# Gate matrices of an expert layer by one float32r product a token, the gate split into two halves side by side

**Profile.** How to read it: one execution, slowest core, us unless ns; L and a number is a source line. 1 busy time by engine, 2 the same in 40 slices (tenths; PEclk the granted TensorE clock), 3 DMA queues, 4 the chain that set the end, 5 groups by cost and what they waited for, 6 DMA issues and landing times.

```text
span 2130.6 us, 28870 instructions
## 1 busy us (share of the span) xinstructions
PE 2110.1 (99%) x10536; PEld 1830.4 (86%) x10536; DVE 1444.4 (68%) x2711; ACT 853.4 (40%) x1295; POOL 1027.8 (48%) x574
## 2 busy tenths in 40 slices
PE   9999999999999999999999999999999999999999
PEld 7767888888777877899999999999998888888887
DVE  7973311110146995369998777778758899999997
ACT  5445422222353454343334444444433333333332
POOL 0303344444333434345567888888853444444441
PEclk9999999999999999999999999999999999999999
DMA  7202444444342222344347899998889999999996
GB/s 250 70 11 81 118 126 112 128 119 116 93 133 70 89 78 80 99 126 120 118 152 235 255 297 298 303 292 261 261 302 359 369 381 376 366 380 374 374 369 235
DMA packets 241656, 446.24 MB, mean 209 GB/s; under 512 B 102595, under 2 KB 152172, under 8 KB 241388
## 3 DMA queue, kind: packets, MB, share of 16 engines
q1 hardware_dynamic: 152992, 301.11, 42.5%
q0 software_dynamic: 55488, 134.83, 19.4%
q10 hardware_dynamic: 33036, 8.46, 1.9%
HBM read 401.38 MB, written 44.51 MB: 209 GB/s over the span
## 4 chain that ended last, share of the span: by engine, by line
PE 87%; DVE 5%; ACT 2%; DMA 1%; issue 1%; DVEq 0%; SPq 0%; ACTq 0%
PE bank L478 27%; PE bank L482 27%; PE bank L481 27%; PE bank L990 3%; PE bank L690 1%; DVE m L2146 1%; DMA wraw<-in_peer_u 1%; PE bank L962 1%; PE bank L678 1%; DVE xn L2147 0%; PE bank L899 0%; DVE isc L2147 0%; PE bank L530 0%; ACT sc L1369 0%; DVE vga L2185 0%
## 5 line engine op out<-in xcount | busy, mean ns | idle before, releaser
L1189 POOL TENSOR_TENSOR WL<-wraw,WH 128x1024 fp32r<-128x1024 f32 x172 | 439.9, 2560 | 695.3 <-ACT WH L1240 695.3
L1240 ACT ACTIVATE WH<-wraw 128x1024 fp32r<-128x1024 f32 x411 | 434.9, 1060 | 601.7 <-PE bank L478 472.7
L478 PE MATMUL bank<-XH,WH 128*128 128x384 f32 (+2 forms) x1840 | 663.9, 361 | 4.3 <-DVE WL L2465 3.5
L482 PE MATMUL bank<-XH,WL 128*128 128x384 f32 (+2 forms) x1840 | 653.1, 355 | 0.0
L481 PE MATMUL bank<-XL,WH 128*128 128x384 f32 (+2 forms) x1840 | 652.7, 355 | 0.0
L478 PEld LDWEIGHTS bank<-XH,WH 128*128 128x128 f32 x1840 | 346.7, 188 | 37.2 <-issue 5.3
L481 PEld LDWEIGHTS bank<-XL,WH 128*128 128x128 f32 x1840 | 346.7, 188 | 29.6 <-issue 1.0
L482 PEld LDWEIGHTS bank<-XH,WL 128*128 128x128 f32 x1840 | 346.1, 188 | 29.6
L2465 DVE TENSOR_TENSOR WL<-wraw,WH 128x1024 fp32r<-128x1024 f32 x239 | 292.0, 1222 | 81.5 <-ACT WH L1240 80.9
L478 PE MATMUL bank<-WH,GH 128*128 128x512 f32 x768 | 298.8, 389 | 0.0
L481 PE MATMUL bank<-WL,GH 128*128 128x512 f32 x768 | 298.8, 389 | 0.0
(11 more groups left out here) (324 smaller groups left out, 2552.3 us busy)
## 6 DMA issues: line engine op xcount, KB each, us to landing
wraw<-in_peer_u SPq DMA_DIRECT2D x128, 512.0 KB, 4.9
wraw<-in_peer_v SPq DMA_DIRECT2D x128, 512.0 KB, 7.1
activations<-ac SPq DMA_DIRECT2D x122, 192.0 KB, 3.9
ar<-activations SPq DMA_DIRECT2D x122, 192.0 KB, 4.8
gr<-gate_matrices SPq DMA_DIRECT2D x124, 128.0 KB, 6.1
wraw<-in_w_gate SPq DMA_DIRECT2D x22, 512.0 KB, 3.6
wraw<-in_w_up SPq DMA_DIRECT2D x22, 512.0 KB, 3.5
wraw<-in_w_down SPq DMA_DIRECT2D x22, 512.0 KB, 3.6
```

The lines of the kernel that those rows point to most:

```text
L478: mm = pe.matmul(out, wh, xh, start=first, stop=False)
L482: return pe.matmul(out, wl, xh, start=False, stop=last)
L1189: pool.tensor_tensor(WL[:, u % NW, 0:m], wraw[:, u % NR, 0:m], WH[:, u % NW, 0:m].bitcast(F32), ALU.subtract).then_inc(s("w_lo"), 1)
L1240: act.activation(WH[:, u % NW, 0:k * n], wraw[:, u % NR, 0:k * n], ACT.Copy).then_inc(s("w_hi"), 1)
```

**Timings so far.**

| what | before |
|---|---|
| time, median of 3 | 2128.17 us (2127.6 to 2128.94) |
| the profiled execution: its own time, its span | 2132.32 us, 2130.6 us |
| busy over the span: PE, DVE, ACT, POOL | 99%, 68%, 40%, 48% |
| busy in the gate stretch, 1153 to 1562 us (409 us): PE, DVE, ACT, POOL | 409.00, 317.86, 192.04, 343.43 us |
| granted clock in the gate stretch | 1.00 |
| low half of an expert's weights on VectorE (L2465) | 1222 ns |
| accumulator read behind each row on VectorE (L2476) | 81 ns |
| gelu of 128x384 out of PSUM on ScalarE (L1684) | 490 ns |

**Computes.**

```python
best, pos = lax.top_k(cand, PEER_TOPK)
expert = jnp.take_along_axis(cand_idx, pos, axis=-1)
gate = jax.nn.softmax(best, axis=-1)
...
def blk(args):
    xb, eb, gb = args
    ub = u_tab[eb]
    vb = v_tab[eb]
    a = jax.nn.gelu(jnp.einsum('td,ted->te', xb, ub, preferred_element_type=jnp.float32))
    return jnp.einsum('te,ted->td', (gb * a).astype(vb.dtype), vb)
```

**Modification.** TensorE's product per token is now float32r with 256 columns instead of float32 with 128: the second operand holds the one-hot matrix weighed by the gate's high half beside the same weighed by its low half. ScalarE weighs (eight small activations for four tokens) and no longer copies the result; VectorE no longer multiplies the gates in, and sums the two halves out of PSUM into `Gs`. Four tokens take two PSUM banks instead of one, and the ring of one-hots has two places instead of four.

```diff
--- before.py
+++ after.py
@@ -56,7 +56,7 @@
 NGT = TD // GTOK
 NGSTAY = 2
 TSTAY = TD - NGSTAY * GTOK
-NQ = 4
+NQ = 2
 NAC = 3
 NAG = 4
 NGA = 3
@@ -415,7 +415,7 @@
             hot = sb("hot", [P, 2, 2 * NT, SEL, SEL], F32, sc)
             sel = sb("sel", [P, 3, NT, HS], F32, sc)
             bsum = sb("bsum", [P, NT * PH], F32, sc)
-        ijcol, gcol = sq, rt
+        ijcol, ghigh = sq, rt
         iota16 = iota128[:, 0:SEL]
         gd = nc.dram_tensor("gate_matrices", (NEXP, P, TSTAY), F32).ap()
         ad = nc.dram_tensor("activations", (NEXP, P, TD), F32).ap()
@@ -428,7 +428,8 @@
 
         with ExitStack() as sc:
             Gs = sb("Gs", [P, 2, NEXP, GTOK], F32, sc)
-            hots = sb("hots", [P, NQ, 2, TOK4, P], F32, sc)
+            hots = sb("hots", [P, NQ, 2, TOK4, P], F32R, sc)
+            weighted = sb("weighted", [P, NQ, TOK4, 2, P], F32R, sc)
 
         gathered = y[:, :, :].rearrange("p (r a) n -> p r (a n)", r=NGATHER)
         gain_row = xn[:, :, :].rearrange("p a n -> p (a n)")
@@ -983,13 +984,15 @@
                             full(mm, "sel", t)
                     tile(("u", x), ("a", x), tokens=TD)
                     for four in fours_of(x):
-                        out = take("gm", four)
-                        pe.wait_ge(s("hots_made"), four - FIRST_FOUR + 1)
                         q = four % NQ
-                        for r in range(TOK4):
-                            mm = pe.matmul(out[:, r * P:(r + 1) * P], hots[:, q, 1, r, :], hots[:, q, 0, r, :],
-                                           start=True, stop=True)
-                        full(mm, "gm", four)
+                        pe.wait_ge(s("hots_weighed"), four - FIRST_FOUR + 1)
+                        for pair in range(2):
+                            out = take("gm", four, pair)
+                            for r in range(2):
+                                both = weighted[:, q, 2 * pair + r, :, :].rearrange("p a n -> p (a n)")
+                                mm = pe.matmul(out[:, 2 * r * P:2 * (r + 1) * P], hots[:, q, 1, 2 * pair + r, :], both,
+                                               start=True, stop=True)
+                            full(mm, "gm", four, pair)
 
             def down():
                 outs = {}
@@ -1143,7 +1146,7 @@
                             store_activation(x - NAC)
                         if x == LOAD_AT:
                             for four in range(NFOUR - NQ, NFOUR):
-                                wait_full(sp, ("gm", four))
+                                wait_full(sp, ("gm", four, 1))
                         if x >= LOAD_AT and (x - LOAD_AT) % 2 == 0:
                             load_weighing((x - LOAD_AT) // 2)
             loaded = NAG
@@ -1215,7 +1218,7 @@
                 if scattered_until(row) == HS > scattered_until(row - 1):
                     pool.wait_ge(s("scattered"), 16 * HS)
                     for four in range(NFOUR - NQ, NFOUR):
-                        wait_full(pool, ("gm", four))
+                        wait_full(pool, ("gm", four, 1))
                     for tt in range(TSCAT // GTOK, NGT - NGSTAY):
                         pool.wait_ge(s(f"g_out{tt}"), 16)
                     for n in range(NAG):
@@ -1692,7 +1695,8 @@
                             tok = slice(t * P, (t + 1) * P)
                             act.activation(ijcol[:, 0, tok], src[:, 0:P], ACT.Copy)
                             act.activation(ijcol[:, 1, tok], src[:, P:2 * P], ACT.Copy)
-                            act.activation(gcol[:, tok], src[:, 2 * P:3 * P], ACT.Copy).then_inc(frees(("sel", t)), 1)
+                            act.activation(ghigh[:, tok].bitcast(F32R), src[:, 2 * P:3 * P], ACT.Copy).then_inc(
+                                s("gates_high"), 1)
                     activate(x)
                     if x == NEXP - 2:
                         for n in range(2):
@@ -1701,21 +1705,28 @@
                         act.wait_ge(s("best_less_max"), 1)
                         flat = best[:, :, :, :].rearrange("p a b c -> p (a b c)")
                         act.activation(flat, flat, ACT.Exp).then_inc(s("gate_exps"), 1)
-                    for four in fours_of(x):
-                        copy_gates(four)
+                    for four in fours_of(x + 1):
+                        weigh_hots(four)
+                    for four in fours_of(x - 1):
+                        store_gates(four)
                     activate_rows(x - FIRST_GATE_UP)
 
-            def copy_gates(four):
+            def weigh_hots(four):
+                act.wait_ge(s("hots_made"), four - FIRST_FOUR + 1)
+                for r in range(TOK4):
+                    tok, t = four * TOK4 + r, four * TOK4 // P
+                    for part, gate in enumerate((ghigh[:, tok:tok + 1], ijcol[:, t - 1, tok - t * P:tok - t * P + 1])):
+                        made = act.activation(weighted[:, four % NQ, r, part, :], hots[:, four % NQ, 0, r, :].bitcast(F32),
+                                              ACT.Copy, scale=gate)
+                made.then_inc(s("hots_weighed"), 1)
+
+            def store_gates(four):
                 per = GTOK // TOK4
                 tt, at = four // per, four % per * TOK4
-                if at == 0 and tt >= TSCAT // GTOK + 2:
-                    act.wait_ge(s(f"g_out{tt - 2}"), 16)
-                src = wait_full(act, ("gm", four))
-                act.activation(Gs[:, tt % 2, :, at:at + TOK4].rearrange("p i t -> p t i"),
-                               src[:, :].rearrange("p (t i) -> p t i", t=TOK4), ACT.Copy).then_inc(frees(("gm", four)), 1)
                 if at + TOK4 == GTOK and tt < NGT - NGSTAY:
                     for n in range(tt * per, (tt + 1) * per):
-                        wait_read(act, ("gm", n))
+                        for pair in range(2):
+                            wait_read(act, ("gm", n, pair))
                     act.dma_start(gd.rearrange("i j t -> j i t")[:, :, tt * GTOK:(tt + 1) * GTOK], Gs[:, tt % 2, :, :]).then_inc(s(f"g_out{tt}"), 16)
 
             def activate_rows(slot):
@@ -2492,17 +2503,28 @@
                 def hots_of(x):
                     for four in fours_of(x):
                         if four >= FIRST_FOUR + NQ:
-                            wait_full(dve, ("gm", four - NQ))
+                            wait_full(dve, ("gm", four - NQ, 1))
                         q, tok = four % NQ, slice(four * TOK4, (four + 1) * TOK4)
-                        link(dve.tensor_tensor(hots[:, q, :, :, :],
-                                               iota128[:, :].unsqueeze(1).unsqueeze(1).to_broadcast([P, 2, TOK4, P]),
-                                               ijcol[:, :, tok].unsqueeze(3).to_broadcast([P, 2, TOK4, P]),
-                                               ALU.is_equal))
-                        dve.tensor_tensor(hots[:, q, 0, :, :], hots[:, q, 0, :, :],
-                                          gcol[:, tok].unsqueeze(2).to_broadcast([P, TOK4, P]), ALU.mult).then_inc(
-                                              s("hots_made"), 1)
+                        dve.tensor_tensor(hots[:, q, :, :, :],
+                                          iota128[:, :].unsqueeze(1).unsqueeze(1).to_broadcast([P, 2, TOK4, P]),
+                                          ijcol[:, :, tok].unsqueeze(3).to_broadcast([P, 2, TOK4, P]),
+                                          ALU.is_equal).then_inc(s("hots_made"), 1)
+
+                def add_gates(four):
+                    per = GTOK // TOK4
+                    tt, at = four // per, four % per * TOK4
+                    if at == 0 and tt >= TSCAT // GTOK + 2:
+                        dve.wait_ge(s(f"g_out{tt - 2}"), 16)
+                    for pair in range(2):
+                        parts = wait_full(dve, ("gm", four, pair))[:, :].rearrange("p (t a i) -> p i t a", t=2, a=2)
+                        dve.tensor_reduce(Gs[:, tt % 2, :, at + 2 * pair:at + 2 * pair + 2], parts, AX_X,
+                                          ALU.add).then_inc(frees(("gm", four, pair)), 1)
 
                 low(LOW_BY_DVE)
+                for t in range(TSCAT // P, NTD):
+                    dve.wait_ge(s("gates_high"), t - TSCAT // P + 1)
+                    dve.tensor_tensor(ijcol[:, t - 1, 0:P], bank_of(("sel", t))[:, 2 * P:3 * P],
+                                      ghigh[:, t * P:(t + 1) * P], ALU.subtract).then_inc(frees(("sel", t)), 1)
                 for t in range(TSCAT // P, NTD):
                     wait_read(dve, ("sel", t))
                 hots_of(FIRST_GATE_UP)
@@ -2515,6 +2537,8 @@
                         for n in range(2):
                             weigh(n)
                     low(unit_at[("u", x)] + 2)
+                    for four in fours_of(x - 1):
+                        add_gates(four)
                     if x == NEXP - 1:
                         low_weighed(0)
                     use_rows(x - FIRST_GATE_UP)
@@ -2529,7 +2553,8 @@
```

(3 more changed lines are left out.)

**Effect.** New time over old: 1.0043, so close to no change.

The changed kernel takes 2140.31 us (median of 4 runs, 2135.51 to 2143.76) against 2128.2 us. The ratio on record is 1.0043 with a 95% interval of 1.0028 to 1.0059, which is some 9 us; the medians are 12.1 us apart. It is slower, where 17 us faster had been forecast. The profiled executions, from which the rows come, took 2132.32 us before and 2135.51 us after, 3.2 us apart.

What follows compares the result with a forecast made beforehand. TensorE was taken to bound the gate stretch; 64 x 0.43 = 27.5 us freed, but with VectorE and GpSimd close only some 17 us was counted, against 2128.2 us before: 2111 us predicted, range 2098 to 2133.

Steps and rivals of the forecast that it cites:

- 17 us faster: Whole kernel: the part of TensorE's freed 27.5 us counted as gain, giving 2111 us; chance of faster 0.74.
- the one on GpSimd: Gate stretch: GpSimd idles only in issue gaps beside 125 scatters of 1.91 us; work not shortened directly; some 17 us counted.
- The 27.5 us of TensorE: Gate stretch, TensorE's float32r products of 256 columns: about 116 ns each, 0.46 us per four; 64 x 0.43 = 27.5 us freed.
- VectorE: Gate stretch: drops the 0.70 us gate multiply, adds two 0.70 us PSUM sums; 4.48 us an expert against TensorE's 4.50.
- The strongest way to a slower kernel: VectorE's strided PSUM sums take 1.11 us each: 5.08 us an expert, stretch 437 instead of 415 us, time 2150 us.
- ScalarE: Gate stretch: swaps a 1.11 us copy for eight small scalings, about 1.8 us, and has room.
- Slower, and not the same: Outcomes for the whole kernel's time: chance 0.17 for slower and 0.09 for the same.

**Why the prediction was wrong.**

**The main cause.** The gate stretch had two full queues before the change, TensorE's and GpSimd's, and the change unloads only one. In the kernel before GpSimd issued 86 gathers, with the scatters among them, in the 417.5 us from its first scatter to its last, one gather every 4.85 us; its only idle time were gaps of 0.3 us between issues and 3 us of waits for its own scatters. TensorE went through four expert groups, three of them with gate products, in 9.22 + 2 x 5.06 = 19.34 us, one every 4.84 us. Every expert group needs one gathered row from GpSimd's queue, VectorE uses it in order, and the one-hots and the low halves of the weights stand behind it. So the stretch could get shorter by next to nothing. With every second scatter left out the changed kernel took 2102.4 us, and the kernel before with the same work left out 2128.8 us: the 26.3 us were there, and GpSimd's queue kept them.

**The step that failed** is the one on GpSimd. The prediction had TensorE's shorter gate products free 27.5 us, saw that GpSimd's only idle time were the gaps between issues and that nothing shortens its work, and still counted on 17 of the 27.5 us. By the profile of the kernel before it should have divided: a queue that needs 4.85 us for an expert group cannot follow a TensorE at 4.50. The busy share of 84% (343 of 409 us) looks like room; it is none, since the rest is a gap after each of 210 issues.

**The 27.5 us of TensorE were right.** They were worked out from a 256-column product at the rate of the 384-column ones. With half of the scatters left out in both kernels, the span from the first gate product to the last fell from 406.9 to 379.7 us, by 27.2 us.

**VectorE was right.** Each sum over 512 elements of PSUM takes 0.68 us, where the prediction had put 0.70. The strongest way to a slower kernel that it named, sums of 1.11 us, did not come about; the kernel is slower for another reason.

**ScalarE was too small, without effect.** Its eight scalings for four tokens were put at 1.8 us; one takes 0.39 us and the next starts 0.29 us later, 2.4 us in all. The Trainium skill's "ScalarE: Activation LUTs" (section "What ACT_TABLE_LOAD costs") gives 186 ns and 0.833 ns an element, some 93 ns more for each pointer operand, and an overlap of some 93 ns between neighbours, by which an estimate for 128 elements and a pointer scale is 386 ns each and 293 ns apart; the trace agrees (a median of 388 ns, 0.29 us apart). With four scalings instead of eight the kernel was not faster (2145.1 us), so the wait of TensorE for ScalarE's output is a link of the chain and not its cause.

**Slower, and not the same.** Where GpSimd paces, each tenth of a microsecond on its issues counts. In the profile of the changed kernel the scatters take 251.0 us instead of 244.3, and the time from the first to the last is 8.1 us longer. Not all of it reaches the end: the last gate product starts 1.9 us later, and the profiled execution, the quickest of the four, took 3.2 us more than that of the kernel before. Where the slower executions lost their time was not recorded. That VectorE's work beside them can lengthen GpSimd's issues is shown by the kernel before with 64 more VectorE operations of 0.70 us and nothing else: its gathers lengthened from 1.24 to 1.35 us, the chain of waits moved to GpSimd, and it took 2138.1 us, 1.0045 times the time before. That it is VectorE's new timing that lengthens the scatters in the changed kernel, where VectorE is busy for 344 instead of 318 us of the stretch, follows from that by likeness; it was not taken apart further.

TensorE's clock may have a part in it. The mean granted clock of the changed kernel's four executions is 0.993 to 0.995; the executions of the kernel before that were made beside the experiments took 2127.1 to 2131.0 us at 0.998 and 2134.7 to 2141.0 us at 0.995. In the stretch the clock was granted in full before (1.00). In the changed kernel it fell to 0.50, the lower level of 1.2 GHz, from 1344.3 to 1347.6 us and from 1515.0 to 1518.2 us, each time around the end of a wait of TensorE for the weighed one-hots (2.95 and 1.93 us). So here the lower clock comes with the waits; what it adds to the time by itself no run separates. It is not the only way to a longer time: the kernel before with the added VectorE work took 2135.1 to 2143.3 us in five of its six executions at 0.998.

**What to carry to other kernels.**

Before a gain on the busiest engine is counted, add up each in-order queue of the stage as busy time plus the gaps behind its own issues, per round of the loop; a queue whose only idle time is "issue" is full, whatever its busy share. Freed time is worth the distance to the next full queue, here next to none (4.85 against 4.84 us a round), and not what was freed. Where such a queue feeds another engine that works in order, everything behind the fed operation in that engine's queue waits too.

**What was not expected of the hardware.**

An indirect DMA's issue on GpSimd takes 0.94 us for a gather of rows and 1.55 us for a scatter at the least in the changed kernel, and up to 1.1 us more. The timeline of the changed kernel shows with what (start, duration; GpSimd first, then VectorE):

```profile
1190.48 1.96 POOL L1203 DMA_INDIRECT gate_matrices<-scat_gate,scat_at  x1 [0.30 <-issue]
1192.75 1.92 POOL L1212 DMA_INDIRECT y<-in_peer_u_rows,gidx  x1 [0.30 <-DVE gdot L2487]
1194.97 0.97 POOL L1212 DMA_INDIRECT y<-in_peer_u_rows,gidx  x1 [0.30 <-issue]
1196.25 1.60 POOL L1203 DMA_INDIRECT gate_matrices<-scat_gate,scat_at  x1 [0.30 <-issue]
```

```profile
1192.57 1.22 DVE L2508 TENSOR_TENSOR hots<-iota,sq 128x1024 fp32r<-128x1024 f32 x1
1193.71 1.22 DVE L2476 TENSOR_TENSOR WL<-wraw,WH 128x1024 fp32r<-128x1024 f32 x1
1194.84 1.28 DVE L2520 TENSOR_REDUCE Gs<-bank 128x256 f32<-128x512 f32 x2
```

The gather at 1192.75, begun while VectorE ran the one-hots and then the low half (L2508 and L2476, each with two inputs in SBUF), took 1.92 us; the one at 1194.97, beside the sums over PSUM, took 0.97. Of the 128 scatters of the changed kernel the 29 with neither L2508 nor L2476 beside them took 1.55 to 1.62 us, and the mean of all is 1.96. The row operation L2487 has two inputs in SBUF too, but 15 of these 29 ran beside it for 0.3 us or more and took no longer than 1.61 us. The Trainium skill's "SBUF — State Buffer" (section "Who interferes with whom") says that a VectorE instruction with two SBUF inputs contends with a GpSimd instruction that reads SBUF, and that a reduction does not on this chip. These rows agree for L2508, L2476 and the sums, and not for L2487. They show what lay beside what; no run here looked at the port itself.
